# Two kinds' heads normed and turned while the other two kinds are still in attention

### What is the reference?

```python
for l in range(DEPTH):                         # DEPTH = 2, SEQ = 256, D_MODEL = 1024
    h = rms_norm(x, norm_mix[l]) @ w_in[l]
    o_a, o_b, o_c, o_d = four attention mixers of h, 4 heads of 64 each
    g_out = norm_out[l].reshape(4, 4, 64)
    heads = concat(rms_norm(o_a, g_out[0]),
                   rms_norm(o_b, g_out[1]) * (1.0 - lam_init),
                   rms_norm(o_c, g_out[2]),
                   rms_norm(o_d, g_out[3]))
    x = x + heads.reshape(B, S, D_MIX) @ w_out[l]
    x = x + peer_ffn(rms_norm(x, norm_ffn[l]), ...)   # 128 x 128 experts, top 16 of each of 8 heads
```

### What was edited?

The eight heads of kinds B and C are normed on VectorE by a Newton root of their own, three rounds from an integer first guess (`mean_part`), between the mixes of the last attention groups. They are then scaled on VectorE (and four of them on ScalarE), turned, and used for the first four pieces of the first half of the output projection. The heads of D and A get the older root (ScalarE, then one Newton step), and are turned between piece 4 and piece 5. The first half takes its slices in the order 2, 4, 3, 5, 6, 0, 7, 1. The factor 1 - lam_init of kind B moves from the scales into the gain of the output norm. The dummy turns go from 34 to 4, in two places. Shortened:

```diff
-WARM_HEADS, WARM_MIX = 34, 4
+WARM_HEADS, WARM_MIX = 4, 4
+HORDER = (2, 4, 3, 5, 6, 0, 7, 1)
+HPAIRS = (1, 2, 3, 0)
...
# TensorE
                     keep_busy(4, WARM_HEADS)
-                    for half in range(2):
-                        pe.wait_ge(heads_ready, past[heads_ready] + half + 1)
-                        pe.wait_ge(heads0_ready, past[heads0_ready] + half + 1)
-                        for tt in (1, 0):
-                            for k in range(half * KD // 2, (half + 1) * KD // 2):
-                                turn_input(tt, k, oall[:, tt, 2 * k:2 * k + 2, :].rearrange("p h d -> p (h d)"), ht_done, 0)
+                    def turn_heads(part):
+
+                        pe.wait_ge(heads_ready, past[heads_ready] + part + 1)
+                        pe.wait_ge(heads0_ready, past[heads0_ready] + part + 1)
+                        for j in HPAIRS[2 * part:2 * part + 2]:
+                            for tt in (1, 0):
+                                for k in (2 * j, 2 * j + 1):
+                                    turn_input(tt, k, oall[:, tt, 2 * k:2 * k + 2, :].rearrange("p h d -> p (h d)"), ht_done, 0)
+                    turn_heads(0)
                     pe.wait_ge(o_ready, past[o_ready] + NG)
+                    keep_busy(4, WARM_HEADS)
...
                     for half in range(2):
-                        for n, k in enumerate(KORDER):
+                        order = (HORDER, KORDER)[half]
+                        for n, k in enumerate(order):
                             if half and n == KD // 2:
                                 turn_x(0)
-                            piece(NPI + half * KD + n, [4 + tt * 2 + half for tt in range(NT)], k, 0, KD + n + 1 if half == 0 else 0)
+                            if half == 0 and n == KD // 2:
+                                turn_heads(1)
+                            piece(NPI + half * KD + n, [4 + tt * 2 + half for tt in range(NT)], k, 0, KD + n + 1 if half == 0 else 0, order)
...
# ScalarE
+                    def first_heads(part):
+
+                        act.wait_ge(rs0_ready, past[rs0_ready] + part + 1)
+                        for n in range(4 + 8 * part, 8 + 8 * part):
+                            ins = A(oall[:, 0, n, :], oall[:, 0, n, :], ACT.Copy, scale=rs[:, 0, n:n + 1])
+                        ins.then_inc(heads0_ready, 1)
                     A(lamt[:, 7:8], ones[:, :], ACT.Sqrt)
+                    first_heads(0)
+                    high_input(1, 0, 2)
                     act.wait_ge(o_ready, past[o_ready] + NG)
                     A(osq[:, 1, 0:4, :], oall[:, 1, 0:4, :], ACT.Square).then_inc(osq_ready, 1)
+                    high_input(1, 2, 4)
                     root_of(ms[:, :, 0:HEADS], root[:, :, 0:HEADS], 1)
-                    act.wait_ge(rs0_ready, past[rs0_ready] + 1)
-                    for half in range(2):
-                        for n in range(8 * half, 8 * half + 4):
-                            ins = A(oall[:, 0, n, :], oall[:, 0, n, :], ACT.Copy, scale=rs[:, 0, n:n + 1])
-                        ins.then_inc(heads0_ready, 1)
-                    high_input(1)
-                    high_pieces(NPI + 4, len(pieces))
+                    high_pieces(NPI + 4, NPI + 5)
+                    first_heads(1)
+                    high_pieces(NPI + 5, NPI + 6)
+                    high_input(1, 4, 6)
+                    high_pieces(NPI + 6, NPI + 7)
+                    high_input(1, 6)
+                    high_pieces(NPI + 7, len(pieces))
...
# VectorE
+                    ch.did(v.tensor_scalar(gain[:, 1, 2:4], gain[:, 1, 2:4], lam_init[:, 1:2], None, ALU.mult))
...
+                    def scale_heads(part):
+
+                        if part == 0:
+                            scaled_ = [(1, slice(4, 12)), (0, slice(8, 12))]
+                        else:
+                            scaled_ = [(1, slice(12, 16)), (1, slice(0, 4)), (0, slice(0, 4))]
+                        for tt, hs in scaled_:
+                            ins = v.tensor_tensor(oall[:, tt, hs, :], oall[:, tt, hs, :], over(rs[:, tt, hs], 2, HD), ALU.mult)
+                        ins.then_inc(heads_ready, 1)
                     for i in range(NG + 3):
                         if i < NG:
                             biased(i)
                         if i == NG:
-                            sums_of_heads(0)
+                            dve.wait_ge(osq_ready, past[osq_ready] + 1)
+                            ch.step(v.tensor_reduce(ss[:, 0, 4:12], osq[:, 0, 4:12, :], X, ALU.add))
                         if i == NG + 1:
-                            sums_by_kind(0)
+                            dve.wait_ge(osq_pool, past[osq_pool] + 1)
+                            ch.step(v.tensor_reduce(ss[:, 1, 4:12], osq_bcd[:, 0:8, :], X, ALU.add))
+                            for r_ in range(4):
+                                mean_part(r_, 0, NT, slice(4, 12), 1.0 / HD)
+                            dve.sem_inc(rs0_ready, 1)
+                            scale_heads(0)
+                        if i == NG + 2:
+                            for a in (0, 12):
+                                ch.step(v.tensor_reduce(ss[:, 0, a:a + 4], osq[:, 0, a:a + 4, :], X, ALU.add))
                         if i >= 3:
                             mixed(i - 3)
-                    sums_by_kind(1)
+                    rest_input(1, 0, 1)
+                    dve.wait_ge(osq_pool, past[osq_pool] + 2)
+                    ch.step(v.tensor_reduce(ss[:, 1, 12:16], osq_bcd[:, 8:12, :], X, ALU.add))
                     dve.wait_ge(osq_ready, past[osq_ready] + 2)
                     ch.step(v.tensor_reduce(ss[:, 1, 0:4], osq[:, 1, 0:4, :], X, ALU.add))
-                    mean_by_root((slice(None), slice(0, NT), slice(0, HEADS)), 1.0 / HD, 1)
-                    ch.step(v.tensor_scalar(rs[:, :, 4:8], rs[:, :, 4:8], lam_init[:, 1:2], None, ALU.mult))
+                    rest_input(1, 1, 2)
+                    mean_by_root((slice(None), slice(0, NT), slice(0, HEADS)), 1.0 / HD, 1, (slice(0, 4), slice(12, 16)))
                     dve.sem_inc(rs0_ready, 1)
-                    for half in range(2):
-                        for tt, hs in ((1, slice(8 * half, 8 * half + 8)), (0, slice(8 * half + 4, 8 * half + 8))):
-                            ins = v.tensor_tensor(oall[:, tt, hs, :], oall[:, tt, hs, :], over(rs[:, tt, hs], 2, HD), ALU.mult)
-                        ins.then_inc(heads_ready, 1)
-                    rest_input(1)
+                    rest_input(1, 2, 3)
+                    scale_heads(1)
+                    rest_input(1, 3)
```

More of the change, by code:

```diff
@@ L331, in build @@
                 (1, "rms_ready gqm_ready cqt_done cqt_ready qka_ready prepped lists_ready best_shift "
-                 "wexp_ready lists_t listt_ready acts_ready rs0_ready yt_cleared diag_ready rs_spread rs_kept"),
+                 "wexp_ready lists_t listt_ready acts_ready yt_cleared diag_ready rs_spread rs_kept"),
                 (2, "osq_ready osq_pool kr_ready up_done up_copied lam_ready y_turned mean_ready root_ready "
-                 "heads_ready heads0_ready yt_act yt_dve"),
+                 "rs0_ready heads_ready heads0_ready yt_act yt_dve"),
                 (3, "k_evicted y_chunk"),
@@ L421, in build @@
         pieces = [(win[c][:, k, :], CHUNKS[c][1]) for c in range(NWC) for k in KORDER]
-        pieces += [(wout[:, k, half * 512:half * 512 + 512], 512) for half in range(2) for k in KORDER]
+        pieces += [(wout[:, k, half * 512:half * 512 + 512], 512) for half in range(2) for k in (HORDER, KORDER)[half]]
         NPI = NWC * KD
@@ L426, in build, with of_input @@
         TBANK = (0, 2, 1, 3)
-        def of_input(n):
-            k = KORDER[n]
+        def of_input(n, u):
+            k = HORDER[n] if u == 1 else KORDER[n]
             return k, ps[:, TBANK[k // 2], k % 2 * SEQ:k % 2 * SEQ + SEQ]
@@ L633, in keep_busy, with piece @@
                             tr(ps[:, bank, col:col + P], ident[:, :])
-                    def piece(n, banks, k, c0=0, fresh=0):
+                    def piece(n, banks, k, c0=0, fresh=0, order=KORDER):
                         w = pieces[n][1]
@@ L647, in piece @@
                                 tk = slice(tt * P, (tt + 1) * P)
-                                ins = mm(ps[:, banks[tt], c0:c0 + w], a_[:, k, tk], w_[:, n % 4, 0:w], k == 0 and i == 0, k == KORDER[-1] and i == 2)
+                                ins = mm(ps[:, banks[tt], c0:c0 + w], a_[:, k, tk], w_[:, n % 4, 0:w], k == order[0] and i == 0, k == order[-1] and i == 2)
                         ins.then_inc(w_used, 1)
@@ L1004, in high_input @@
                         for n in range(lo, hi):
-                            k, src = of_input(n)
-                            act.wait_ge(done, past[done] + before + k // 2 + 1)
+                            k, src = of_input(n, u)
+                            act.wait_ge(done, past[done] + before + (HPAIRS.index(k // 2) if u == 1 else k // 2) + 1)
```

(6 more changed lines are left out.)

### What did one profiled run look like?

The page is one execution under the profiler, slowest core; times in us unless marked ns, Lnnn a source line. Parts: engine busy times, 40 slices in busy tenths (PEclk is TensorE's granted clock), DMA queues, the critical chain, the costliest instruction groups (busy, mean ns, idle before and its releaser), DMA issues.

```text
span 1586.2 us, 32182 instructions
## 1 busy us (share of the span) xinstructions
PE 1564.7 (99%) x11412; PEld 1529.6 (96%) x11412; DVE 1047.0 (66%) x2621; ACT 553.0 (35%) x1536; POOL 676.1 (43%) x556
## 2 busy tenths in 40 slices
PE   7999999999999999999999999999999999999998
PEld 6888999999999999999978899999999999999998
DVE  4774899688888543444467757996888884443434
ACT  5686522645554000000067865126555530000000
POOL 6616613555555333232165275236434552333331
PEclk9999999999999999999999999999999999999999
DMA  9026298999999999999961252989999999999996
GB/s 362 7 113 263 92 341 319 348 410 410 410 409 409 407 408 407 405 409 410 401 230 54 120 226 107 358 296 385 409 410 409 410 410 408 409 409 409 405 405 249
DMA packets 141943, 525.77 MB, mean 331 GB/s; under 512 B 16160, under 2 KB 19744, under 8 KB 139424
## 3 DMA queue, kind: packets, MB, share of 16 engines
q1 hardware_dynamic: 86336, 322.57, 51.9%
q0 software_dynamic: 55520, 202.14, 32.5%
HBM read 523.60 MB, written 1.05 MB: 331 GB/s over the span
## 4 chain that ended last, share of the span: by engine, by line
PE 94%; ACT 2%; DVE 1%; DMA 1%; POOL 1%; issue 0%; SPq 0%; DVEq 0%; ACTq 0%
PE ps L609 92%; PE ps L606 2%; DMA grid<-in_w_in 1%; ACT grid L987 0%; ACT grid L297 0%; POOL wl L577 0%; ACT wh L1023 0%; ACT grid L973 0%; DVE x L1484 0%; POOL wl L571 0%; ACT fhl L1009 0%; ACT grid L1086 0%; DVE gqm L1312 0%; DVE grid L1478 0%; DVE fhl L1295 0%
## 5 line engine op out<-in xcount | busy, mean ns | idle before, releaser
L609 PE MATMUL ps<-grid,ring 128*128 128x160 f32 (+1 forms) x3712 | 521.1, 299 | 0.4 <-issue 0.4
L609 PE MATMUL ps<-grid,nat 128*128 128x160 f32 (+1 forms) x3712 | 520.3, 299 | 0.0
L609 PEld LDWEIGHTS ps<-grid,ring 128*128 128x128 f32 x3712 | 508.7, 190 | 1.0 <-issue 0.8
L609 PEld LDWEIGHTS ps<-grid,nat 128*128 128x128 f32 x3712 | 508.6, 190 | 0.0
L1713 DVE SCALAR_TENSOR_TENSOR grid<-grid,amount 128x1024 f32<-128x1024 f32 x96 | 123.4, 1285 | 157.7 <-DMA grid<-in_peer_v,lists 157.7
L1713 DVE SCALAR_TENSOR_TENSOR grid<-gath_a,amount,grid 128x1024 f32<-128x1024 f32 x94 | 120.8, 1285 | 138.5 <-DMA gath_a<-in_peer_v,lists 138.1
L591 POOL DMA_INDIRECT gath_a<-in_u_rows,lists x96 | 130.4, 1358 | 176.8 <-DVE dots L1682 121.8
L571 POOL TENSOR_TENSOR wl<-grid,wh 128x512 fp32r<-128x512 f32 (+2 forms) x128 | 142.1, 1143 | 126.4 <-ACT wh L1023 109.4
L591 POOL DMA_INDIRECT gath_a<-in_peer_v,lists x96 | 101.7, 1059 | 202.1 <-DMA nat<-in_peer_v 79.0
L591 POOL DMA_INDIRECT grid<-in_peer_v,lists x96 | 101.5, 1057 | 191.6 <-DMA ring<-in_peer_v 62.3
L1023 ACT ACTIVATE wh<-grid 128x512 fp32r<-128x512 f32 (+2 forms) x128 | 67.9, 575 | 311.2 <-DMA grid<-in_w_in 273.0
(11 more groups left out here) (202 smaller groups left out, 1724.9 us busy)
## 6 DMA issues: line engine op xcount, KB each, us to landing
nat<-in_peer_v SPq DMA_DIRECT2D x128, 512.0 KB
ring<-in_peer_v SPq DMA_DIRECT2D x128, 512.0 KB
nat<-in_peer_u SPq DMA_DIRECT2D x104, 512.0 KB
ring<-in_peer_u SPq DMA_DIRECT2D x104, 512.0 KB
grid<-in_peer_u SPq DMA_DIRECT2D x48, 512.0 KB, 5.2
grid<-in_peer_wq SPq DMA_DIRECT2D x8, 2048.0 KB, 10.5
grid<-in_w_out SPq DMA_DIRECT2D x2, 4096.0 KB, 12.4
grid<-in_w_in SPq DMA_DIRECT2D x3, 2048.0 KB, 16.2
```

The source lines that it names most:

```text
L609: return nc.tensor.matmul(dst, a, b, start=first, stop=last)
```

### How long did it take before?

| what | before |
|---|---|
| median of 3 runs | 1587.3 us (1586.93 to 1587.57) |
| profiled execution | 1588.01 us, span 1586.2 us |
| TensorE matmul busy | 1564.7 us (99% of the span) |
| VectorE busy | 1047.0 us (66%) |
| ScalarE busy | 553.0 us (35%) |
| GpSimd busy | 676.1 us (43%) |
| TensorE's share of the chain that ended last | 94% |
| granted TensorE clock, mean | 0.999 |

### What did the forecast say?

TensorE was taken to bound this stretch, once per layer. The sum 116.85 + 8 x 1.36 + 0.5 + 1.05 = 129.3 us, against 129.4 before, saved 0.2 us in all: 1587.0 us, range 1583.8 to 1591.5.

### What happened to the run time?

Change in run time: +0.16%.

The changed kernel takes 1589.25 us (median of 22 runs, 1588.13 to 1591.51), the kernel before 1587.27 us (22 runs, 1585.88 to 1588.22). The ratio is 1.0016, with a 95% interval of 1.001 to 1.0021: 2.0 us slower.

What follows compares the result with a forecast made beforehand.

Steps and rivals of the forecast that it cites:

- The first output piece starts 1.9 us earlier: Start of the output projection on TensorE: first piece near 116.85 us instead of 118.78, some 1.9 us earlier.
- the sum: End of the first half of the output projection: 129.3 us against 129.4 before, 0.1 us gained per layer.
- The 13 root steps of about 0.21 us: Newton root on VectorE in the attention tail: 13 small steps, some 0.21 us each with handover, about 2.75 us added.
- The pieces of the first half wait about 0.5 us for their low parts: First half of the output projection: pieces 3 and 4 wait about 0.5 us for their low parts.
- the second scaling done at 9.85 us: VectorE after the last mix: second scales put at 120.25 us and the second scaling at 121.85 us.
- The second eight turns cost 1.05 us: TensorE between piece 4 and piece 5: eight turns, 1.0 us of the 2.02, entered in the sum as 1.05.
- The weight loads behind the scaled heads start later, with time to spare: Weight loads behind the scaled heads: start about 4 us later, with more than that to spare before use.
- With 4 dummy turns TensorE idles some 2.4 us; if its clock falls for two pieces, each layer loses 2.7 us: Fewer dummy turns: clock possibly falling to 1.2 GHz, giving 1592.5 us; chance of slower overall 0.22.

### Why was the prediction wrong?

The prediction was 1587.0 us, 0.2 us under the kernel before, with a range of 1583.8 to 1591.5. The measured 1589.25 us lies in the range, but on the other side: 2.0 us slower.

**The main cause.** The output projection does start 1.81 us earlier, and two side effects of the change cost more than what is left of that gain. The changed kernel lets TensorE's granted clock fall to 1.2 GHz by cutting the dummy turns, and it lets GpSimd subtract a weight piece while VectorE is in the second root or the second scaling, which holds VectorE for 1.09 us. In the profile the held VectorE costs layer 0 1.1 us and the clock costs layer 1 1.46 us. With both taken away (20 dummy turns, GpSimd held back until the fourth low part of the input is written) the changed kernel took 1585.87 us, at 0.9994 of the kernel before (0.9985 to 1.0003), against 1.0016 (1.001 to 1.0021) with both in. The stretch from the last mix to the turns of x went from 22.99 us before to 23.77 and 24.11 us in the two layers of the changed kernel, and to 22.66 and 22.65 us with both taken away (called the repaired kernel below).

**Each hides the other.** With the clock alone repaired (20 dummy turns) the kernel took 1588.49 us and both layers lost to GpSimd (23.75 and 23.74 us, 1.09 us over the 22.66 of the repaired kernel). With GpSimd alone held back it took 1587.66 us, and in its profile both layers lost to the clock (24.13 and 23.52 us); the two of its 11 executions whose mean granted clock was 1.000 took 1585.99 and 1586.48 us. The losses don't add, and the reason is in the traces: ScalarE may copy the high part of the fifth weight piece only when TensorE is done with the first. At full clock TensorE is done in time: that copy follows ScalarE's root without a wait, at 119.09 us, 1.81 us after the first piece starts, and GpSimd's subtraction of that weight piece falls on the root step of VectorE (0.19 us, now 1.28), which sits ahead of the low part that the third piece waits for. At half clock ScalarE waits 1.33 us for TensorE and the copy starts 2.88 us after the first piece starts (906.46 against 903.58), GpSimd meets the scaling instead (1.09 us, now 2.18), and what follows it, the low part of the fourth input slice, is done at 909.37 us, ahead of its use at 909.92.

Of VectorE held by GpSimd the Trainium skill, "SBUF — State Buffer", section "SBUF: two separate sides", says that these two share one pair of SBUF ports, that whoever comes first has it for its whole instruction, and that a VectorE instruction with two inputs in SBUF is one of those that block. The trace agrees: the root step reads two tensors in SBUF and ends at 121.11 us, 0.03 us after GpSimd's subtraction.

**Point by point.**

- *The first output piece starts 1.9 us earlier* (116.85 us against 118.78, though the sum counted from 118.54, so 1.69). Right. From the first dummy turn after the last mix to the first piece were 6.54 us before (112.00 to 118.54) and 4.73 us after in layer 0 (112.55 to 117.28) and in the repaired kernel (112.20 to 116.93): 1.81 us. In layer 1 of the changed kernel, where the last four dummy turns ran at half clock, it was 5.09 us (898.49 to 903.58). The 13 root steps of about 0.21 us took 2.6 us (111.38 to 113.93).
- *The pieces of the first half wait about 0.5 us for their low parts.* This is the step that failed, together with the clock below, which the sum put at nothing. The term was 1.35 us in layer 0 (6.79 us for four pieces that are 5.44), of which 0.90 is one idle wait. Counted from the first dummy turn, the forecast had the second scaling done at 9.85 us (121.85 less 112.00); it was done at 10.49 in layer 0, and at 9.40 in the repaired kernel. The VectorE instructions were taken at the durations that they had before, where GpSimd was idle from 111.30 to 122.43 us. The change moves ScalarE's copy for the fifth piece ahead of the second scaling, and with it GpSimd's work into VectorE's. Without GpSimd the term is 0.25 us (5.69 less 5.44).
- *The second eight turns cost 1.05 us.* Nearly right: 1.21 to 1.22 us from the first turn to the next piece (124.07 to 125.28, 122.62 to 123.84), of which 0.18 is a wait for ScalarE.
- *The weight loads behind the scaled heads start later, with time to spare.* Nothing contradicts it: the time from the turns of x to the next turns of x is 8.06 us, before 8.04, and from there to the first expert products 57.40 us in both.
- *With 4 dummy turns TensorE idles some 2.4 us; if its clock falls for two pieces, each layer loses 2.7 us.* This was named only as the strongest way to slower, with nothing for it in the sum. The idle time was 2.08 us, the mechanism was right, and the size was about double what was measured: in layer 1 the stretch is 1.46 us longer than in the repaired kernel (24.11 against 22.65), with half clock for some 3 us. It belonged in the likeliest case: the kernel before with its 34 dummy turns cut to 4, and no other change, took 1590.27 us (ratio 1.0021, 1.0012 to 1.003), so what the 30 turns buy there is 3.4 us in all.

The sum with the measured terms: a layer gains 1.81 us, pays 1.22 us for the second turns and 0.25 us for waits, net 0.34 us gained, as in the repaired kernel. In a layer at full clock the held VectorE costs 1.09 us and turns it into a loss of 0.75 (layer 0: 0.78). In a layer where the clock falls, the clock costs 1.46 us in its place, 0.36 of it before the first piece and 1.10 in the first four, and the loss is 1.12. The measured time lies in the range by the range's width, not by the sum, which held neither cost.

Of the clock the Trainium skill, "TensorE: Matmul & The Clock Gate", section "What's actually happening", says that the slow state is the default and that activity releases it. The trace agrees as far as it goes: 20 dummy turns in the place of 4 kept 1.00 through both layers.

Open: why in one profile of the changed kernel the clock fell in layer 1 and not in layer 0, with the same 2.08 and 0.57 us of idle time before both. Also open is how many layers it hits in each of the 22 executions, as only the profiled one can be read window by window. Their mean granted clocks say that it is not rare: 13 of the 22 have 0.997 or 0.998 (the profiled one, in which one layer's clock fell, 0.998) and nine 0.999, where 31 of 33 executions of the kernel before have 1.000 and two 0.999, so the nine settle nothing.

### What carries over to other kernels?

When work is moved into another engine's idle time, look up in the trace which third engine the move also starts earlier, and whether its instructions now run beside those that the chain waits for; a duration that VectorE had while GpSimd was idle (here 0.19 us for a root step) need not hold when GpSimd works beside it (1.28 us). Before cutting dummy work that keeps TensorE's clock up, read the wait that is left for it to fill: here that wait was 2.7 us, 4 turns left 2.08 us of it idle and the clock fell, 20 turns left 0.34 us and it stayed; no number between them was tried. And where one repair alone seems to bring little, try the two suspected costs together before calling either harmless: one may be standing where the other would have been.

### What did the hardware show?

- VectorE can be held until a GpSimd instruction ends: a step of 128 x 32 elements took 1.28 us instead of 0.19 beside a GpSimd subtraction of 1.29 us; another time three scalings took 2.18 us instead of 1.09, and the GpSimd subtraction beside them 1.53 instead of 1.29.
- The granted clock fell to 0.50 with no idle time longer than 2.08 us, after eight turns and another 0.57 us of idle; a filler of 2.35 us of turns (20 of them) kept it at 1.00 in both layers of two profiles. With GpSimd held back and 4 turns, it fell in layer 1 right behind an idle time of 2.09 us: the eight turns that followed took 1.64 us instead of 1.06.
- The same idle pattern led to a fall in one layer and to none in the other, so one layer or one profile that stays at 1.00 does not show that a pattern is safe.
